# Eight of the 31 taps of a depthwise convolution on GpSimd, with an accumulator of its own

## The chip, the cores and the metric

The kernel runs on one core of one Trainium2 chip. Its engines are TensorE (PE in the profile; PEld its weight loads), VectorE (DVE), ScalarE (ACT), GpSimd (POOL) and SyncE (SP, which issues transfers). The metric is the device time of one execution in microseconds, less being better; the time given is the median of several runs.

## What is computed

One step of a one-layer decoder for a prompt of 1024 tokens and 8 single-token samples. A mixer (window attention beside a convolution branch), a product-key expert layer and a gated side input follow each other:

```python
def conv_branch(glu_hist, dw_w, dw_b, ln_g, ln_b):
    y = lax.conv_general_dilated(glu_hist, dw_w[:, None, :], window_strides=(1,), padding='VALID',
                                 dimension_numbers=('NWC', 'WIO', 'NWC'), feature_group_count=D_CONV)
    y = layernorm(y + dw_b, ln_g, ln_b)
    return jax.nn.silu(y)
...
        h = rmsnorm(xp, norm_mix[i])
        q, k, v, glu = mixer_inputs(h, w_in[i], q_gain[i], k_gain[i])
        att = prompt_window_attention(q, k, v, attn_sinks[i])
        conv_in = jnp.concatenate([jnp.zeros((glu.shape[0], CONV_STATE, D_CONV), glu.dtype), glu], axis=1)
        cvo = conv_branch(conv_in, conv_dw_w[i], conv_dw_b[i], conv_ln_g[i], conv_ln_b[i])
        mixed = jnp.concatenate([att, cvo], axis=-1)
...
        xp = finish(xp, mixed, ...)
```

The convolution has 512 channels (D_CONV), 31 taps per channel, and looks back over 30 tokens. All data are float32.

## The kernel before

The program has two blocks that follow each other: `mixer` (the first 560 us or so) and `experts` (the rest). In each, every engine has a program of its own, written out by hand in order; semaphores tie them. A semaphore's wait stands in the engine's program and holds all that comes after it on that engine.

The mixer goes through the prompt in 8 tiles of 128 tokens (`NT` = 8, `P` = 128), t = 0 to 7, tiles 1 to 5 in a hardware loop; the samples come behind them as a ninth pass. The tiles overlap: while the attention and the convolution of tile t run, TensorE already projects tile t+1. Most on-chip data are views of one SBUF tensor, `arena`, so the profile shows most operands under that name; ZB and TB are the two PSUM tensors.

The convolution works on transposed data: `gluT` holds 4 groups (`CT`) of 128 channels, each over 30 old tokens and 128 new ones. One tap (`conv_tap`, L617) is four VectorE instructions, one per channel group, of 128x128 elements each: tap 0 writes `acc` as product plus bias (`tensor_scalar`, L622); every other tap multiplies a shifted slice of `gluT` by the tap's weight per channel and adds `acc` (`scalar_tensor_tensor`, L624). After each tap VectorE waits on its own semaphore (`steps.link`).

VectorE's program spreads the 31 taps over a tile:

- `first_taps` (L628): 7 taps (`FIRST_TAPS`) of the next tile as soon as `gluT` is copied out of PSUM (L595, `gluT_copied`), after the row norm of the tile after it (L561, L562).
- In `prompt_tile` (L633): the scores with their bias (L639), the maximum (L641 to L644, `m_ready`), the gain of the next tile (L566, `hT_ready`), the residual of the tile before (L615, waits for TensorE's `o_ready`), then 7 taps more (`EARLY_TAPS`), the softmax product (L651 to L653, `p_ready`), the last 17 taps (`conv_done`), the copy of the last 30 tokens to the front of `gluT` (L658), the sums of squares of the next tile's heads (L571, waits for ScalarE's square, L433), the layer norm (L600 to L605), heads and GLU of the next tile (L576 to L591), SiLU (L610).

TensorE per tile (L789): the projection of the next tile in four banks (L736), of which the first two wait for `hT_ready`; then the transposes of the softmax (`p_ready`), the third bank, the attention product (L807), the fourth bank (`z_ready`), the transposes of the convolution's result (`conv_done`, L762), the heads and GLU transposes, the output product in parts (L777), the next scores (L759) and the transposes of the tile after next.

ScalarE takes what TensorE leaves in PSUM: exponentials of the scores (L469), copies, square of the heads (L433).

GpSimd prepares constants, then in the mixer's loop does one copy per tile, behind `m_ready`, which sets one half of the attention bias (L414; read from the next tile's L639 on). After that it waits; in the expert block it issues the gathers (L1078) one by one, each by its own instruction (DMA_INDIRECT), into a ring of 13 row buffers. In that block VectorE does per gathered row a dot product with `HP`, which lies in PSUM (L1327), and between these the ranking of the experts, in which L1292 and L1295 take two tensors in SBUF.

Of the kernel before, what the change touches and what calls it, by code (L numbers as in the profile page):

```python
# [6 lines left out]
ALU = mybir.AluOpType  # L7
# [3 lines left out]
P = 128  # L11
# [8 lines left out]
CONV = D - QW  # L20
CT = CONV // P
TAPS = 31
# [8 lines left out]
ARENA = 52900  # L31
# [88 lines left out]
def carve(arena, start):  # L120

    at = [start]

    def take(*shape):
        size = 1
        for s in shape:
            size *= s
        view = arena[:, at[0]:at[0] + size]
        at[0] += size
        if len(shape) == 2:  # L130
            view = view.rearrange("p (a b) -> p a b", b=shape[1])
        elif len(shape) == 3:
            view = view.rearrange("p (a b c) -> p a b c", b=shape[1], c=shape[2])
        return view
    take.at = at
    return take
# [48 lines left out]
def mixer(nc, ident, eps, norm_cols, arena, x1, x_prompt, x_sample, cache_k, cache_v, state_conv, norm_mix, w_in,  # L185
# [5 lines left out]
    with ExitStack() as ctx:  # L191
        def sem(name):
            return ctx.enter_context(nc.semaphore(name))
# [18 lines left out]
        gluT = take(CT, HIST + P)  # L212
# [5 lines left out]
        acc = take(CT, P)  # L218
# [3 lines left out]
        chan = take(CT, TAPS + 3)  # L222
# [18 lines left out]
        hist = hT.rearrange("p a b -> p (a b)")[:, 0:CT * NB * TAPS].rearrange("p (c b j) -> p c b j", c=CT, b=NB)  # L241
        prod = squares[:, 0:CT * NB * TAPS].rearrange("p (c b j) -> p c b j", c=CT, b=NB)
        assert take.at[0] <= ARENA, take.at[0]
        s_qT = TB[:, 0:QW].rearrange("p (i t) -> p i t", t=P)

        ssq, rms, rstd = stat[:, 0:1], stat[:, 1:2], stat[:, 2:3]
# [26 lines left out]
        gluT_copied = sem("gluT_copied")  # L273
        zero_ready, new_glu_taken = sem("zeros_ready"), sem("new_glu_taken")
        s_probs = qT.rearrange("p i t -> p (i t)")[0:HEADS * NB, 0:SKEYS]
        s_probsT = qT.rearrange("p i t -> p (i t)")[:, 256:256 + HEADS * NB]
        pool_step = sem("pool_step")

        def hold(eng, carrier, s, value):

            eng.wait_ge(s, value)
            eng.sem_inc(carrier, 1)
# [4 lines left out]
        def _(sp):  # L287
# [90 lines left out]
            sp.wait_ge(copied_over, (2 * NB + 1) * 16)  # L378
            sp.wait_ge(outs_stored, 3 * 16)

        @block.gpsimd
        def _(pool):
            steps = Chain(pool, pool_step)
            steps.link(nc.gpsimd.memset(ident[:, :], 0.0))
            nc.gpsimd.affine_select(out=ident[:, :], in_=ident[:, :], compare_op=ALU.not_equal, fill=1.0, base=0,
                                    pattern=[[-1, P]], channel_multiplier=1).then_inc(const_made, 1)
            nc.gpsimd.memset(eps[:, :], EPS).then_inc(const_made, 1)

            nc.gpsimd.memset(kwin[:, 0:P], 0.0).then_inc(window_cleared, 1)
            nc.gpsimd.memset(vwin[:, 0, :], 0.0).then_inc(window_cleared, 1)  # L390
            nc.gpsimd.memset(gluT[:, :, 0:HIST], 0.0).then_inc(window_cleared, 1)

            steps.link(nc.gpsimd.iota(probs[:, 0, :], [[-1, WIN]], base=P, channel_multiplier=1,
                                      allow_small_or_imprecise_dtypes=True))
            for h in range(HEADS):
                last = nc.gpsimd.tensor_scalar(bias[:, h, :], probs[:, 0, :], -2.0 ** (-8.0 * (h + 1) / HEADS), 0.0,
                                               ALU.mult, ALU.add)
            steps.link(last)
            steps.link(nc.gpsimd.affine_select(out=bias[:, :, :], in_=bias[:, :, :], compare_op=ALU.is_ge, fill=NEG, base=P,
                                               pattern=[[0, HEADS], [-1, WIN]], channel_multiplier=1))  # L400
            steps.link(nc.gpsimd.affine_select(out=bias[:, :, :], in_=bias[:, :, :], compare_op=ALU.is_ge, fill=NEG, base=0,
                                               pattern=[[0, HEADS], [1, WIN]], channel_multiplier=-1))
            steps.link(nc.gpsimd.tensor_copy(bias_prev[:, :, :], bias[:, :, 0:P]))
            nc.gpsimd.memset(bias[:, :, 0:P], NEG).then_inc(bias_set, 1)

            steps.link(nc.gpsimd.memset(own[0:HEADS * NB, :], 1.0))
            steps.link(nc.gpsimd.affine_select(out=own[0:HEADS * NB, :], in_=own[0:HEADS * NB, :], compare_op=ALU.is_ge,
                                               fill=0.0, base=0, pattern=[[-HEADS, NB]], channel_multiplier=1))
            steps.link(nc.gpsimd.affine_select(out=own[0:HEADS * NB, :], in_=own[0:HEADS * NB, :], compare_op=ALU.is_ge,
                                               fill=0.0, base=HEADS - 1, pattern=[[HEADS, NB]], channel_multiplier=-1))  # L410
            nc.gpsimd.memset(new_rows[:, :], 0.0).then_inc(const_made, 1)
            with pool.Fori(0, NT) as t:
                hold(pool, pool_on, m_ready, t + 1)
                nc.gpsimd.tensor_copy(bias[:, :, 0:P], bias_prev[:, :, :]).then_inc(bias_set, 1)  # L414
            pool.wait_ge(bias_set, NT + 1)
            nc.gpsimd.memset(q_blocks, 0.0).then_inc(const_made, 1)
            pool.wait_ge(pT_ready, NT)
            nc.gpsimd.memset(probs.rearrange("p a b -> p (a b)")[:, 2 * CONV:2 * CONV + D], 0.0).then_inc(zero_ready, 1)
# [131 lines left out]
                                 ACT.Copy).then_inc(ranking["keysT_copied"], 1)  # L550


        FIRST_TAPS, EARLY_TAPS = 7, 7
        D_FIRST, D_STEPS = 4 + FIRST_TAPS, 42
        TT = nc.vector.tensor_tensor

        @block.vector
        def _(dve):
# [58 lines left out]
            def conv_tap(j):  # L617

                for c in range(CT):
                    src, w = gluT[:, c, j:j + P], chan[:, c, j:j + 1]  # L620
                    if j == 0:
                        last = nc.vector.tensor_scalar(acc[:, c, :], src, w, chan[:, c, TAPS:TAPS + 1], ALU.mult, ALU.add)  # L622
                    else:
                        last = nc.vector.scalar_tensor_tensor(out=acc[:, c, :], in0=src, scalar=w, in1=acc[:, c, :],  # L624
                                                              op0=ALU.mult, op1=ALU.add)
                return last

            def first_taps(t, steps):  # L628
                dve.wait_ge(gluT_copied, t + 1)
                for j in range(FIRST_TAPS):  # L630
                    steps.link(conv_tap(j))

            def prompt_tile(t, next_rows, norm_rows, first=False):  # L633
                steps = Chain(dve, dve_step, t * D_STEPS + D_FIRST)

                dve.wait_ge(s_ready, t + 1)
                dve.wait_ge(bias_set, t + 1)
                flat = probs.rearrange("p h k -> p (h k)")
                steps.link(nc.vector.scalar_tensor_tensor(out=flat, in0=TB[:, :], scalar=HD ** -0.5,  # L639
                                                          in1=bias.rearrange("p h k -> p (h k)"), op0=ALU.mult, op1=ALU.add))  # L640
                steps.link(nc.vector.tensor_reduce(top[:, :], probs[:, :, :], AX.X, ALU.max))  # L641
                steps.link(TT(top[:, :], top[:, :], sinks[:, :], ALU.max))
                steps.link(TT(dsink[:, :], sinks[:, :], top[:, :], ALU.subtract))
                nc.vector.tensor_scalar(ntop[:, :], top[:, :], -1.0, None, ALU.mult).then_inc(m_ready, 1)  # L644
                x_gain(t + 1, next_rows)
                if not first:
                    residual(t - 1, P)
                for j in range(FIRST_TAPS, FIRST_TAPS + EARLY_TAPS):
                    steps.link(conv_tap(j))
                dve.wait_ge(e_ready, t + 1)  # L650
                steps.link(TT(den[:, :], den[:, :], esink[:, :], ALU.add))  # L651
                steps.link(nc.vector.reciprocal(rden[:, :], den[:, :]))
                TT(probs[:, :, :], probs[:, :, :], rden[:, :].unsqueeze(2).to_broadcast([P, HEADS, WIN]), ALU.mult).then_inc(p_ready, 1)  # L653
                for j in range(FIRST_TAPS + EARLY_TAPS, TAPS - 1):
                    steps.link(conv_tap(j))
                conv_tap(TAPS - 1).then_inc(conv_done, 1)

                steps.link(nc.vector.tensor_copy(gluT[:, :, 0:HIST], gluT[:, :, P:P + HIST]))  # L658
                qk_sums(t + 1, next_rows)
                conv_norm(t, P, steps)  # L660
                heads_and_glu(t + 1, next_rows, steps)
                silu(t, P)
                if norm_rows:
                    gluT_copy(t + 1)
                    x_norm(t + 2, norm_rows, steps)
                    first_taps(t + 1, steps)
                assert steps.n == (D_STEPS if norm_rows else D_STEPS - 1 - FIRST_TAPS), steps.n

            steps = Chain(dve, dve_step)
# [960 lines left out]
```

## Time and profile before

| | |
|---|---|
| median of 3 runs | 3370.78 us (3368.08 to 3371.01) |
| profiled execution | 3372.78 us, its span 3371.1 us |
| mean granted TensorE clock | 0.903 |
| busy: TensorE, VectorE, GpSimd, ScalarE | 76%, 78%, 59%, 19% of the span |
| GpSimd busy in the mixer's middle tiles | 1.04 us of 58 |

The span runs from the first to the last instruction of the profiled execution. A clock of 1.0 is 2.4 GHz, 0.5 is 1.2 GHz. Busy shares are averages over two blocks with different limits: the expert block moves 396 GB/s through its gathers, the mixer's middle tiles some 28 GB/s.

### The profile page before, as it was taken

How to read it: one execution, taken by the hardware profiler on the slowest of the kernel's cores; microseconds unless marked ns; L12 is line 12 of the kernel's file. 1: busy time of each engine (PE TensorE's matmuls, PEld its weight loads, DVE VectorE, ACT ScalarE, POOL GpSimd, SP SyncE). 2: the span in 40 equal slices, each digit the busy share in tenths (PEclk: the TensorE clock that was granted, in tenths of full speed). 3: DMA queues.
4: the chain of work that ended last, by engine and by line, in shares of the span. 5: the costliest groups of instructions: out<-in, count | busy, mean ns of one | idle time of the engine just before them, and what ended most of it. 6: DMA issues, size and time to landing. Idle time of an engine off the chain costs nothing.

```text
span 3371.1 us, 27956 instructions
## 1 busy us (share of the span) xinstructions
PE 2566.4 (76%) x7838; PEld 1250.0 (37%) x7838; DVE 2623.5 (78%) x5916; ACT 634.9 (19%) x1411; POOL 1997.2 (59%) x2104
## 2 busy tenths in 40 slices
PE   6898998277778777877787678767867776778768
PEld 3555545134334333433343333333433333333323
DVE  4889894988887878787878887788778877897843
ACT  2332323111111111111111111111111111121101
POOL 1000000677777777777777777777777777777672
PEclk8999998589889898989899989998998899999889
DMA  6010004899999999999999999999999999999994
GB/s 202 19 38 19 31 30 188 319 392 410 411 411 404 411 411 407 405 411 405 403 403 411 407 404 409 411 408 400 405 411 407 400 411 411 405 400 408 408 357 185
DMA packets 318210, 1144.81 MB, mean 340 GB/s; under 512 B 37648, under 2 KB 41360, under 8 KB 317040
## 3 DMA queue, kind: packets, MB, share of 16 engines
q0 software_dynamic: 297216, 1082.26, 80.9%
q1 hardware_dynamic: 20856, 60.93, 5.0%
q8 instruction: 59, 0.97, 0.1%
q14 instruction: 79, 0.65, 0.1%
HBM read 1133.85 MB, written 10.72 MB: 340 GB/s over the span
## 4 chain that ended last, share of the span: by engine, by line
DMA 30%; DVE 18%; POOL 17%; PE 10%; issue 8%; ACT 0%; DVEq 0%; POOLq 0%
DMA arena<-in_peer_v_dram,arena 24%; POOL arena L1078 17%; DVE arena L1327 6%; DMA arena<-in_peer_u_dram,arena 6%; PE VA L1503 6%; PE QB L1537 3%; DVE XP L1339 2%; DVE arena L1257 2%; DVE arena L1254 2%; DVE arena L1261 1%; DVE arena L1292 1%; DVE arena L1295 1%; DVE arena L1296 1%; PE QB L1483 1%; PE QB L1586 0%
## 5 line engine op out<-in xcount | busy, mean ns | idle before, releaser
L1503 PE MATMUL VA<-arena 128*128 128x512 f32 x3032 | 1628.0, 677 | 689.4 <-DMA arena<-in_peer_v_dram,arena 563.4
L1327 DVE CUSTOM_DVE_ANT_0 arena<-arena,HP 128x1024 f32<-128x1024 f32 x1024 | 1231.3, 1219 | 496.5 <-DMA arena<-in_peer_u_dram,arena 492.3
L1078 POOL DMA_INDIRECT arena<-in_peer_u_dram,arena x1032 | 990.5, 960 | 399.1 <-issue 273.5
L1078 POOL DMA_INDIRECT arena<-in_peer_v_dram,arena x1032 | 985.1, 955 | 388.5 <-issue 261.9
L1503 PEld LDWEIGHTS VA<-arena 128*128 128x128 f32 x3032 | 603.7, 214 | 1620.7 <-issue 1300.0
L1151 ACT ACTIVATE arena<-ident,arena 128x128 f32<-128x128 f32 x758 | 279.9, 396 | 1194.9 <-PE VA L1503 1188.2
L1339 DVE SCALAR_TENSOR_TENSOR XP<-arena,XP 128x1024 f32<-128x1024 f32 x258 | 332.0, 1287 | 31.7 <-DMA arena<-in_peer_v_dram,arena 24.5
L1483 PEld LDWEIGHTS QB<-arena 128*128 128x128 f32 x2304 | 268.2, 192 | 34.6 <-issue 34.6
L624 DVE SCALAR_TENSOR_TENSOR arena<-arena 128x128 f32<-128x128 f32 x960 | 273.4, 348 | 7.9
L414 POOL COPY arena<-arena 128x1024 f32<-128x1024 f32 x8 | 8.3, 1042 | 452.9 <-DVE arena L644 452.9
L1483 PE MATMUL QB<-arena 128*128 128x128 f32 x2304 | 268.6, 275 | 2.6 <-PEq L191 2.6
L736 PE MATMUL ZB<-arena 128*128 128x512 f32 (+3 forms) x576 | 226.5, 550 | 11.8 <-DVE arena L566 11.8
L736 PEld LDWEIGHTS ZB<-arena 128*128 128x128 f32 (+1 forms) x576 | 103.4, 182 | 125.6 <-issue 108.3
L777 PE MATMUL ZB<-arena 128*128 128x512 f32 (+1 forms) x288 | 137.6, 630 | 0.0
L1257 DVE FIND_INDEX8 arena<-arena 128x8 uint32<-128x128 f32 (+1 forms) x432 | 135.4, 329 | 0.0
L1537 PE MATMUL QB<-arena 128*128 128x512 f32 (+1 forms) x288 | 131.5, 603 | 1.3 <-DVE arena L1358 1.3
L1254 DVE MAX8 arena<-arena 128x8 f32<-128x128 f32 (+1 forms) x432 | 116.9, 326 | 16.1 <-ACT arena L1128 12.4
L723 PE MATMUL TB<-ident,arena 128*128 128x128 f32 (+5 forms) x270 | 45.5, 317 | 65.7 <-DVE arena L605 24.8
L1327 DVE DVE_READ_ACCUMULATOR2_ANT arena<- 128x1 f32 x1024 | 84.4, 82 | 0.0
L1537 PEld LDWEIGHTS QB<-arena 128*128 128x128 f32 (+1 forms) x288 | 52.4, 183 | 75.2 <-issue 72.5
L777 PEld LDWEIGHTS ZB<-arena 128*128 128x128 f32 (+1 forms) x288 | 53.4, 193 | 69.1 <-issue 69.1
L1121 ACT ACTIVATE arena<-QB 128x512 f32<-128x512 f32 x36 | 21.5, 597 | 281.9 <-PE QB L1483 281.9
(185 smaller groups left out, 1360.4 us busy)
## 6 DMA issues: line engine op xcount, KB each, us to landing
arena<-in_peer_u_dram,arena POOLq DMA_INDIRECT x1032, 11.2
arena<-in_peer_v_dram,arena POOLq DMA_INDIRECT x1032, 11.2
arena<-x SPq DMA_DIRECT2D x17, 512.0 KB, 6.8
arena<-in_x_prompt_dram SPq DMA_DIRECT2D x16, 512.0 KB
arena<-in_peer_wq_dram SPq DMA_DIRECT2D x8, 1024.0 KB, 14.1
arena<-in_w_in_dram SPq DMA_DIRECT2D x8, 896.0 KB, 12.7
x<-arena SPq DMA_DIRECT2D x8, 512.0 KB
arena<-in_w_ple_gate_dram SPq DMA_DIRECT2D x1, 4096.0 KB, 17.2
```

The costliest lines, as they stand in the source:

```text
L624: last = nc.vector.scalar_tensor_tensor(out=acc[:, c, :], in0=src, scalar=w, in1=acc[:, c, :], op0=ALU.mult, op1=ALU.add)
L736: return nc.tensor.matmul(ZB[0:R, cols], hT[:, k, 0:R], win_w[:, k, cols], start=(k == 0), stop=(k == KD - 1))
L777: last = nc.tensor.matmul(ZB[0:R, (first_bank + c) * BANK:(first_bank + c + 1) * BANK], mixedT[:, k, 0:R], wout_w[:, k, c * BANK:(c + 1) * ...
L1078: nc.gpsimd.indirect_dma_start(rows[slot(turn)], None, table, bass.IndirectOffsetOnAxis(ap=index, axis=0)).then_inc(landed[slot(turn)], 16)
L1151: nc.scalar.activation(diag[:, n % DIAGS, :], ident[:, :], ACT.Copy, scale=weights[:, t % 2, k:k + 1]).then_inc(diag_ready, 1)
L1254: last = nc.vector.max(out[:, m, part8], values[:, m, :])
L1257: last = nc.vector.max_index(out_i[:, m, part8], out[:, m, part8], values[:, m, :])
L1327: nc.vector.tensor_tensor_reduce(out=row, in0=row, in1=HP[:, :], scale=1.0, scalar=0.0, op0=ALU.mult, op1=ALU.add, accum_out=dots[:, t % 2 ...
L1339: nc.vector.scalar_tensor_tensor(out=XP[:, :], in0=rows[slot(turn)], scalar=weight, in1=XP[:, :], op0=ALU.mult, op1=ALU.add).then_inc(vd_u ...
L1483: last = nc.tensor.matmul(QB[:, bank + a * P:bank + (a + 1) * P], wq[k][:, m * P:(m + 1) * P], hT[:, k, :], start=(k == 0), stop=(k == KD ...
L1503: last = nc.tensor.matmul(VA[:, c:c + BANK], diag[:, n % DIAGS, :], rows[slot(turn)][:, c:c + BANK], start=v_turn(t, k) == 0, stop=v_turn( ...
L1537: last = nc.tensor.matmul(QB[0:R, c:c + BANK], h3T[:, k, 0:R], w_gate[:, k, c:c + BANK], start=(k == 0), stop=(k == KD - 1))
```

## The change

Taps 0 to 7 leave VectorE. GpSimd does them for all four channel groups at a time: one 128x512 product into `pool_acc` for tap 0, then per tap one product into `pool_prod` and one sum into `pool_acc`, 15 instructions per tile, each waiting for the one before. They start when `gluT_copied` says that the tile's data are there, and stand ahead of the bias copy in GpSimd's loop. VectorE does taps 8 to 30 (the bias goes with tap 8), now in groups of 6, 6 and 11, then waits for GpSimd's `pool_taps` and adds `pool_acc` into `acc` with one 128x512 `tensor_tensor`, which signals `conv_done`. The two new buffers lie at the end of `arena`, which the mixer doesn't use otherwise. The samples' convolution is as before.

```diff
--- before.py
+++ after.py
@@ -241,6 +241,8 @@
         hist = hT.rearrange("p a b -> p (a b)")[:, 0:CT * NB * TAPS].rearrange("p (c b j) -> p c b j", c=CT, b=NB)
         prod = squares[:, 0:CT * NB * TAPS].rearrange("p (c b j) -> p c b j", c=CT, b=NB)
         assert take.at[0] <= ARENA, take.at[0]
+        side = carve(arena, ARENA - 2 * CONV)
+        pool_prod, pool_acc = side(CT, P), side(CT, P)
         s_qT = TB[:, 0:QW].rearrange("p (i t) -> p i t", t=P)
 
         ssq, rms, rstd = stat[:, 0:1], stat[:, 1:2], stat[:, 2:3]
@@ -274,7 +276,7 @@
         zero_ready, new_glu_taken = sem("zeros_ready"), sem("new_glu_taken")
         s_probs = qT.rearrange("p i t -> p (i t)")[0:HEADS * NB, 0:SKEYS]
         s_probsT = qT.rearrange("p i t -> p (i t)")[:, 256:256 + HEADS * NB]
-        pool_step = sem("pool_step")
+        pool_step, pool_taps = sem("pool_step"), sem("pool_taps_done")
 
         def hold(eng, carrier, s, value):
 
@@ -378,6 +380,8 @@
             sp.wait_ge(copied_over, (2 * NB + 1) * 16)
             sp.wait_ge(outs_stored, 3 * 16)
 
+        POOL_TAPS = 8
+
         @block.gpsimd
         def _(pool):
             steps = Chain(pool, pool_step)
@@ -409,7 +413,24 @@
             steps.link(nc.gpsimd.affine_select(out=own[0:HEADS * NB, :], in_=own[0:HEADS * NB, :], compare_op=ALU.is_ge,
                                                fill=0.0, base=HEADS - 1, pattern=[[HEADS, NB]], channel_multiplier=-1))
             nc.gpsimd.memset(new_rows[:, :], 0.0).then_inc(const_made, 1)
+            def early_taps(t, base):
+                on = Chain(pool, pool_step, base)
+                hold(pool, pool_on, gluT_copied, t + 1)
+                for j in range(POOL_TAPS):
+                    src, w = gluT[:, :, j:j + P], chan[:, :, j:j + 1].to_broadcast([P, CT, P])
+                    if j == 0:
+                        on.link(nc.gpsimd.tensor_tensor(pool_acc, src, w, ALU.mult))
+                    else:
+                        on.link(nc.gpsimd.tensor_tensor(pool_prod, src, w, ALU.mult))
+                        last = nc.gpsimd.tensor_tensor(pool_acc, pool_acc, pool_prod, ALU.add)
+                        if j < POOL_TAPS - 1:
+                            on.link(last)
+                last.then_inc(pool_taps, 1)
+                assert on.n == 2 * POOL_TAPS - 2, on.n
+
+            pool.wait_ge(cols_made, 2)
             with pool.Fori(0, NT) as t:
+                early_taps(t, t * (2 * POOL_TAPS - 2) + steps.n)
                 hold(pool, pool_on, m_ready, t + 1)
                 nc.gpsimd.tensor_copy(bias[:, :, 0:P], bias_prev[:, :, :]).then_inc(bias_set, 1)
             pool.wait_ge(bias_set, NT + 1)
@@ -550,8 +571,8 @@
                                  ACT.Copy).then_inc(ranking["keysT_copied"], 1)
 
 
-        FIRST_TAPS, EARLY_TAPS = 7, 7
-        D_FIRST, D_STEPS = 4 + FIRST_TAPS, 42
+        FIRST_TAPS, EARLY_TAPS = 6, 6
+        D_FIRST, D_STEPS = 4 + FIRST_TAPS, 42 - POOL_TAPS + 1
         TT = nc.vector.tensor_tensor
 
         @block.vector
@@ -618,7 +639,7 @@
 
                 for c in range(CT):
                     src, w = gluT[:, c, j:j + P], chan[:, c, j:j + 1]
-                    if j == 0:
+                    if j == POOL_TAPS:
                         last = nc.vector.tensor_scalar(acc[:, c, :], src, w, chan[:, c, TAPS:TAPS + 1], ALU.mult, ALU.add)
                     else:
                         last = nc.vector.scalar_tensor_tensor(out=acc[:, c, :], in0=src, scalar=w, in1=acc[:, c, :],
@@ -627,7 +648,7 @@
 
             def first_taps(t, steps):
                 dve.wait_ge(gluT_copied, t + 1)
-                for j in range(FIRST_TAPS):
+                for j in range(POOL_TAPS, POOL_TAPS + FIRST_TAPS):
                     steps.link(conv_tap(j))
 
             def prompt_tile(t, next_rows, norm_rows, first=False):
@@ -645,15 +666,16 @@
                 x_gain(t + 1, next_rows)
                 if not first:
                     residual(t - 1, P)
-                for j in range(FIRST_TAPS, FIRST_TAPS + EARLY_TAPS):
+                for j in range(POOL_TAPS + FIRST_TAPS, POOL_TAPS + FIRST_TAPS + EARLY_TAPS):
                     steps.link(conv_tap(j))
                 dve.wait_ge(e_ready, t + 1)
                 steps.link(TT(den[:, :], den[:, :], esink[:, :], ALU.add))
                 steps.link(nc.vector.reciprocal(rden[:, :], den[:, :]))
                 TT(probs[:, :, :], probs[:, :, :], rden[:, :].unsqueeze(2).to_broadcast([P, HEADS, WIN]), ALU.mult).then_inc(p_ready, 1)
-                for j in range(FIRST_TAPS + EARLY_TAPS, TAPS - 1):
+                for j in range(POOL_TAPS + FIRST_TAPS + EARLY_TAPS, TAPS):
                     steps.link(conv_tap(j))
-                conv_tap(TAPS - 1).then_inc(conv_done, 1)
+                dve.wait_ge(pool_taps, t + 1)
+                TT(acc[:, :, :], acc[:, :, :], pool_acc, ALU.add).then_inc(conv_done, 1)
 
                 steps.link(nc.vector.tensor_copy(gluT[:, :, 0:HIST], gluT[:, :, P:P + HIST]))
                 qk_sums(t + 1, next_rows)
```

## Rows read from the trace of the kernel before

**Rows 1.** Busy time by stretches; columns us, engines busy, PEclk, DMA share, GB/s.
```profile
286.00:344.00 58.00, 51.50 (x186) 29.24 (x185) 52.40 (x150) 18.88 (x42) 1.04 (x1) 0.94 0.08 27
```

**Rows 2.** VectorE in order of time, 286 to 344 us: start, us, instruction.
```profile
286.55 7.01 DVE L624 SCALAR_TENSOR_TENSOR arena<-arena 128x128 f32<-128x128 f32 x24
...
294.18 2.29 DVE L639 SCALAR_TENSOR_TENSOR arena<-TB,arena 128x2048 f32<-128x2048 f32 x1 [0.62 <-DVE arena L624]
...
299.33 1.23 DVE L566 TENSOR_TENSOR arena<-ZB,norm_cols 128x1024 f32<-128x1024 f32 x1
...
302.02 1.23 DVE L615 TENSOR_TENSOR arena<-ZB,arena 128x1024 f32<-128x1024 f32 x1 [1.46 <-PE ZB L777]
...
303.16 8.18 DVE L624 SCALAR_TENSOR_TENSOR arena<-arena 128x128 f32<-128x128 f32 x28
...
311.82 2.29 DVE L653 TENSOR_TENSOR arena<-arena 128x2048 f32<-128x2048 f32 x1
...
314.03 19.93 DVE L624 SCALAR_TENSOR_TENSOR arena<-arena 128x128 f32<-128x128 f32 x68
...
334.13 0.82 DVE L571 TENSOR_REDUCE arena<-arena 128x10 f32<-128x640 f32 x1
```

**Rows 3.** TensorE in order of time, the same tile; in brackets idle before.
```profile
301.72 13.90 PE L736 MATMUL ZB<-arena 128*128 128x512 f32 x32
...
315.45 1.91 PE L723 MATMUL TB<-ident,arena 128*128 128x128 f32 x16
...
327.42 3.72 PE L736 MATMUL ZB<-arena 128*128 128x256 f32 x16
...
334.01 0.66 PE L723 MATMUL TB<-ident,arena 128*128 128x128 f32 x4 [2.87 <-DVE arena L624]
```

**Rows 4.** Who waited for whom in the mixer: total us, times, longest.
```profile
PEld TB L723 <- DVE arena L624: 22.6, 7, 3.3
```

**Rows 5.** Groups of the mixer: busy us, mean ns of one, idle before.
```profile
L414 POOL COPY arena<-arena 128x1024 f32<-128x1024 f32 x8 | 8.3, 1042 | 452.9 <-DVE arena L644 452.9
...
L610 DVE TENSOR_TENSOR arena<-arena 128x512 f32<-128x512 f32 x8 | 5.5, 693 | 12.6 <-ACT arena L453 12.6
...
L396 POOL TENSOR_SCALAR arena<-arena 128x256 f32<-128x256 f32 x8 | 3.1, 406 | 0.3
```

**Rows 6.** Tile 0 in order of time, TensorE and then VectorE.
```profile
67.82 16.64 PE L736 MATMUL ZB<-arena 128*128 128x512 f32 x32 [10.53 <-DVE arena L566]
...
96.26 3.72 PE L736 MATMUL ZB<-arena 128*128 128x256 f32 x16
...
100.82 0.82 DVE L571 TENSOR_REDUCE arena<-arena 128x10 f32<-128x640 f32 x1 [2.21 <-ACT arena L433]
```

**Rows 7.** VectorE and GpSimd in the expert block, in order of time.
```profile
613.01 1.22 DVE L1327 CUSTOM_DVE_ANT_0 arena<-arena,HP 128x1024 f32<-128x1024 f32 x1
613.07 0.94 POOL L1078 DMA_INDIRECT arena<-in_peer_u_dram,arena  x1 [0.30 <-issue]
...
618.05 1.04 POOL L1078 DMA_INDIRECT arena<-in_peer_u_dram,arena  x1 [0.30 <-issue]
...
1702.21 0.69 DVE L1292 TENSOR_TENSOR arena<-arena 128x512 f32<-128x512 f32 x1
1702.94 0.69 DVE L1295 TENSOR_TENSOR arena<-arena 128x512 f32<-128x512 f32 x1
...
1702.27 1.45 POOL L1078 DMA_INDIRECT arena<-in_peer_v_dram,arena  x1 [0.30 <-issue]
...
3042.30 0.74 DVE L1295 TENSOR_TENSOR arena<-arena 128x512 f32<-128x512 f32 x1
...
3042.32 0.94 POOL L1078 DMA_INDIRECT arena<-in_peer_u_dram,arena  x1 [0.30 <-issue]
...
3188.06 1.06 POOL L1078 DMA_INDIRECT arena<-in_peer_v_dram,arena  x1 [0.30 <-issue]
```

**Rows 8.** TensorE alone by stretches of tile 0: us, busy, PEclk, DMA, GB/s.
```profile
67.80:70.80 3.00, 2.98 (x4) 0.50 0.00 0
```

## The prediction

> **What bounds the kernel now.** I read the busy table by stretches first, then VectorE and TensorE in order of time over one tile of the mixer, then who waited for whom, and last the expert stage for places where VectorE and GpSimd are active together. The mixer takes about the first 560 us of the 3371 us span; the change touches nothing behind it, so what the mixer gains or loses moves the whole expert stage by as much. In a middle tile of the mixer VectorE is busy 52.4 of 58 us and TensorE 51.5 of 58 [rows 1]: the reader is to see two engines that are both nearly full, so that relief on one soon meets the other. The tile from 286 to 344 us shows where each waits. VectorE does the first taps, then scores, maximum, gain and residual, then more taps, the softmax product and the last 17 taps without a pause [rows 2]. TensorE waits for VectorE's last tap only 2.87 us, at 334.01, having been free since 327.42 + 3.72 = 331.14 [rows 3]; that wait occurs in seven tiles of eight [rows 4]. Elsewhere the slack between the two is small. The gain L566 ends at 299.33 + 1.23 = 300.56 and the projection that needs it starts at 301.72, straight after other matmuls: slack 1.16. The softmax product ends at 311.82 + 2.29 = 314.11, TensorE wants it at 315.45: slack 1.34 [rows 2, 3].
>
> **What the change removes and adds, on VectorE.** 68 instructions of a tap took 19.93 us [rows 2], 0.293 each, a tap of four 1.17. Eight taps are 9.38 us per tile. The new sum is one 128x512 product-like instruction with both inputs in arena, as L610: 0.69 us [rows 5]. Net 8.69 us per tile, 69.5 us over eight tiles, if VectorE alone set the end.
>
> It does not. With one tap less in the first group (6 for 7), VectorE reaches the scores 1.17 us earlier, but L615 still waits for TensorE's product until 302.02. With one less in the second group the softmax product ends at 312.94; then come 11 taps, 44 x 0.293 = 12.9, and the sum 0.69: the convolution is done at 326.5. TensorE is free only at 331.14, so 4.6 us of the relief is slack. What follows then hangs on TensorE: its last projection, ScalarE's square of it, the sums L571. Tile 0 shows this order already: there the projection ends at 96.26 + 3.72 = 99.98 and L571 starts at 100.82 after waiting for ScalarE, 0.84 later [rows 6]. In the tile shown L571 would start at 331.14 + 0.84 = 331.98 and not 334.13: 2.15 us per tile, in seven tiles 15.1; tile 0, where TensorE stood 10.53 us until the gain [rows 6], wins the one tap, 1.2. So with everything on GpSimd hidden the change is worth 16 us.
>
> **What GpSimd's work costs.** It is 15 instructions of 128x512 per tile, eight products and seven sums, each waiting for the one before, from the copy of gluT (L595) on. No row shows a GpSimd instruction with two tensor inputs. Nearest: its copy of 1024 elements per partition, 1.04 us, and its 256-element multiplication, 0.41 [rows 5]. The line through these two gives 0.62 for 512, the lower end, if both inputs come in together; twice the copy, 2.08, is the upper end. I take 1.04, since two inputs of 512 are as many elements read as the copy's. 15 x 1.04 = 15.6 us, and the softmax maximum and the wait on the sum come later than that: GpSimd itself is in time, and its copy into bias (L414), now queued behind the taps, is next needed one tile later.
>
> A page has its own price: the Trainium skill, GPSIMD Engine Reference, section 3.1, gives 4497 ns for a tensor_tensor of 2048 float32; a quarter, 1.12 us, is my estimate from it, and by it the forecast would be about 10 us higher.
>
> The open price is what these instructions do to VectorE's, and the expert stage tells. A gather on GpSimd takes 0.94 us as a rule [rows 7]. At 1702.27 one took 1.45, 0.51 more: VectorE had just started L1292, which reads two tensors in SBUF, and the gather went on at 1702.78, when that was about over (1702.21 + 0.69 = 1702.90), ahead of the next such instruction at 1702.94. At 613.07 one started inside L1327, whose second input lies in PSUM, and took its 0.94 [rows 7]. Going through the stage in order of time I counted 41 gathers that began inside an L1295 (two SBUF inputs): 40 of them, from 618.05 to 3188.06, took over 1.0 us; of 784 that began inside an L1327 none did. So a two-input VectorE instruction shuts GpSimd's read out until it ends. The one of the 41 that kept its 0.94, at 3042.32, came just as its L1295 started, and there L1295 took 0.74 for 0.69 [rows 7]: VectorE was held, but a gather reads one index per partition, so the hold is short. A GpSimd instruction that streams 1024 elements beside VectorE's two-input instructions has no row. Bounds: nothing, or all of its 1.04 us. I take all, as the nearest rows show waiting for the whole instruction, and a waiting gather getting in at the next boundary.
>
> The Trainium skill, SBUF — State Buffer, section "Who interferes with whom", says the same of both directions: a VectorE instruction with two SBUF inputs and a GpSimd instruction that reads SBUF exclude each other, and whichever comes second stands still until the first is done. The trace agrees for GpSimd behind VectorE; for VectorE behind a long GpSimd instruction no row here shows it. By that rule the change costs what the next paragraph sums; without it, it gains the 16 us.
>
> **The sum.** A tap's instruction has two SBUF inputs (gluT and acc). After gluT is copied VectorE does L562 and the 24 instructions of six taps, 25 in a row; GpSimd's 15 start at the same moment and go in between, one each. VectorE's first group then takes 15.6 us more, less the tap that moved, 1.17: the gain L566 ends 14.4 later. TensorE has 1.16 of slack, so its projection starts 13.27 us late, and it stands idle for that. What comes then hides: the residual finds its product ready, and softmax product and convolution are done before TensorE asks (about 326.0 against 328.7, 339.6 against 344.4). The 2.15 us come off. The idle also costs clock: in tile 0, after 10.53 us of idle, the first 3 us of the projection ran at a granted 0.50, the lower level (1.2 GHz) [rows 8], and the 32 matmuls took 16.64 us for 13.90 [rows 3, 6], 2.74 more; I add that. Per tile 13.27 - 2.15 + 2.74 = 13.9, for seven tiles 97; tile 0, with no slack on TensorE and its low clock paid already, 14.4. Together 111 us on the profiled execution's own 3372.8, which is 2 us above the median of the runs and 1.7 above its span: 3484, and on the median's footing 3481.
>
> **Rivals.**
> 1. *GpSimd gets in only where VectorE pauses.* The four instructions of a tap overlap; only between taps does VectorE wait for itself. Then six GpSimd instructions fall into the first taps (6.2 us lost; 6.2 - 1.17 - 1.16 = 3.9 us of stall), the rest runs under scores, maximum and gain, 294 to 303 us, which read PSUM or one input. Per tile 3.9 - 2.15 = 1.8, times seven 12, tile 0 5: 3390. For it: they follow each other at 0.293 us with no pause that the rows show. Against: the gather of 1702 got in at the first boundary.
> 2. *No lasting hindrance: faster.* Had GpSimd's reads streamed beside VectorE's, or cost VectorE under 2.3 us in the first group (1.16 of slack and the tap moved), the 16 us are kept: 3357 or 3355. It decides at 2.3 us of loss per tile; above some 4.5 us the change is slower. Against it the 40 of 41 and the one that held VectorE; for it, that this one held it for 0.05 us alone.
> 3. *The full 69.5 us*: 3301. It needs TensorE to follow a shorter tile, and TensorE's own work is 51.5 of 58 us with a chain behind it; I give it almost nothing.
>
> **How the numbers follow.** The full exchange one for one has 0.6, rival 1 0.16, rival 2 and 3 together 0.16, a result near zero (loss in VectorE about as large as the gain) 0.05, something longer than my high end 0.03. Within the first, an instruction of 0.62 us gives stalls of 7.0 and some 40 to 60 us, 3413 to 3431; one of 1.4 gives 5.4 us more per tile, 3524; 2.08 would give over 3600, which I leave out. The range from 3365 to 3530 leaves out rivals 2 and 3 and the longest; the likeliest case's own is 3415 to 3530. About 0.2% is what a measurement of this kernel can tell from no change: faster 0.16, same 0.06, slower 0.78.
>
> **What would show it.** Right: the first taps of a tile (24 instructions) stretch from about 7 to over 20 us, single ones over 1 us, while GpSimd's 15 run beside them; TensorE waits on the gain in every tile, some 13 us, and a granted clock near 0.5 follows; the wait of 2.87 us for the last tap is gone. Wrong: the taps keep 0.29 us and GpSimd's products stretch instead (rival 2), or the GpSimd instructions bunch under the scores and the maximum (rival 1), or VectorE waits ahead of the new sum, which would mean that a GpSimd instruction costs over 2 us.

## The result, and the profile after

The change makes the kernel slower: median 3462.29 us (3461.18 to 3466.65, 5 runs) against 3370.78 (3368.08 to 3371.25, 5 runs); the ratio is 1.0277, 95% interval 1.0265 to 1.0288. The forecast was 3481, with a range from 3365 to 3530. The profiled execution took 3462.29 us, its span is 3460.6; against the profiled 3372.78 of before that is 89.5 us more. One execution of run 2 below took 6239 us, the other four 3355 to 3360; its ratio is made from these four.

Lines move by 21 to 22 in the changed kernel (a tap is L643 and L645, the gain L587, the residual L636, the gathers L1100). First VectorE and GpSimd in order of time over a middle tile: start, duration, instruction, in brackets the idle time before it and who ended it. These rows answer to [rows 2] and [rows 5].

```profile
329.10 0.68 DVE L616 COPY arena<-ZB 128x512 f32<-128x512 f32 x1
...
330.55 4.66 DVE L643 TENSOR_SCALAR arena<-arena 128x128 f32<-128x128 f32 x4
335.25 16.32 DVE L645 SCALAR_TENSOR_TENSOR arena<-arena 128x128 f32<-128x128 f32 x20
352.15 2.29 DVE L660 SCALAR_TENSOR_TENSOR arena<-TB,arena 128x2048 f32<-128x2048 f32 x1 [0.58 <-DVE arena L645]
...
357.30 1.23 DVE L587 TENSOR_TENSOR arena<-ZB,norm_cols 128x1024 f32<-128x1024 f32 x1
...
359.58 7.00 DVE L645 SCALAR_TENSOR_TENSOR arena<-arena 128x128 f32<-128x128 f32 x24
...
369.26 12.88 DVE L645 SCALAR_TENSOR_TENSOR arena<-arena 128x128 f32<-128x128 f32 x44
382.18 0.69 DVE L678 TENSOR_TENSOR arena<-arena 128x512 f32<-128x512 f32 x1
...
391.70 0.82 DVE L592 TENSOR_REDUCE arena<-arena 128x10 f32<-128x640 f32 x1 [8.69 <-ACT arena L454]
```

```profile
329.96 1.58 POOL L422 TENSOR_TENSOR arena<-arena 128x512 f32<-128x512 f32 x1 [40.73 <-DVE arena L616]
331.62 1.05 POOL L424 TENSOR_TENSOR arena<-arena 128x512 f32<-128x512 f32 x1
332.75 1.26 POOL L425 TENSOR_TENSOR arena<-arena 128x512 f32<-128x512 f32 x1
...
347.55 1.26 POOL L425 TENSOR_TENSOR arena<-arena 128x512 f32<-128x512 f32 x1
```

The reader is to see the first six taps, 24 instructions that take 7.0 us when nothing is beside them: here they run from 330.55 to 335.25 + 16.32 = 351.57, 21.0 us. In the same time GpSimd does its 15 instructions, 329.96 to 347.55 + 1.26 = 348.81. As soon as GpSimd is done with its reading, VectorE has its old pace again: the second group takes 7.00 for 24 instructions, the third 12.88 for 44. The sum L678 follows the last tap without a wait.

A closer look at the first of them, the same view over narrower stretches, shows single instructions:

```profile
330.55 1.07 DVE L643 TENSOR_SCALAR arena<-arena 128x128 f32<-128x128 f32 x1
...
332.67 1.42 DVE L643 TENSOR_SCALAR arena<-arena 128x128 f32<-128x128 f32 x1
...
335.25 1.37 DVE L645 SCALAR_TENSOR_TENSOR arena<-arena 128x128 f32<-128x128 f32 x1
...
348.88 0.34 DVE L645 SCALAR_TENSOR_TENSOR arena<-arena 128x128 f32<-128x128 f32 x1
```

A 128x128 instruction that lasted 0.35 us (one every 0.29, since they overlap) now lasts up to 1.42. Of the 24, the first 15 last 1.07 to 1.42, one beside each of GpSimd's 15 instructions, and end 0.08 to 0.15 us after it: the one that starts at 332.67 ends at 334.09, the GpSimd sum beside it at 332.75 + 1.26 = 334.01. The last nine, from 348.88 on, when GpSimd is done, last 0.34 or 0.35 again. So one VectorE instruction gets done per GpSimd instruction.

TensorE in the same tile, and who waited for whom in the mixer (total us, times, longest), against [rows 3], [rows 4] and [rows 6]:

```profile
358.58 16.74 PE L758 MATMUL ZB<-arena 128*128 128x512 f32 x32 [11.51 <-DVE arena L587]
...
394.92 1.11 PE L745 MATMUL TB<-ident,arena 128*128 128x128 f32 x4 [3.63 <-DVE arena L626]
```

```profile
PE ZB L758 <- DVE arena L587: 99.6, 9, 21.7
DVE arena L592 <- ACT arena L454: 94.4, 9, 28.0
```

TensorE stands 11.51 us until the gain is there, in place of coming straight from other matmuls; over the mixer these waits add up to 99.6 us, 21.7 of them in tile 0, where it was 10.53 before. After the stall the 32 matmuls take 16.74 us for 13.90. The 2.87 us that it waited for the last tap are gone; now VectorE waits, 8.69 us, for ScalarE's square behind TensorE's last projection. The granted clock, TensorE alone by stretches (us, busy, PEclk, DMA share, GB/s), as in [rows 8]:

```profile
340.10:347.10 7.00, 6.98 (x17) 1.00 0.00 0
358.60:361.60 3.00, 3.00 (x4) 0.50 0.32 128
361.60:364.60 3.00, 3.00 (x5) 0.58 0.38 135
```

Before the stall it is the full 2.4 GHz (1.00), after it 1.2 GHz (0.50) for 3 us and part of the next 3.

The ledger of this tile: from one L616 to the next is 399.61 - 329.10 = 70.51 us, before (L595) it was 58.11 (342.05 - 283.94). The 12.4 us between are 11.51 of stall, 2.84 of clock, less 2.87 for the wait that is gone, plus 0.95, since the wait ahead of the layer norm's transposes (394.92) grew from 2.68 to 3.63 when the sums L592 came to stand behind ScalarE. This tile is one of the longer ones. The seven steps from one L616 to the next are 10.2 to 12.5 us longer than before, 11.4 on average, and the clock's part differs: behind the stalls of tiles 1 to 6 the 32 matmuls take 15.45 to 15.63 us in three tiles and 16.67 to 16.93 in the other three. The mixer's last residual starts at 652.02 in place of 559.20, 92.8 us later; the rest of the span is 3 us shorter, which I did not follow up.

### The profile page after: what moved, and what is told of

Its sections match the earlier page's. It is cut to its first block, busy times and chain, and to the rows that moved or that the text cites. A ratio compares the mean times of both kernels' runs of the same rounds, so it can differ in the third digit from the quotient of the medians.

```text
span 3460.6 us, 27921 instructions
## 1 busy us (share of the span) xinstructions
PE 2604.1 (75%) x7838; PEld 1268.2 (37%) x7838; DVE 2667.1 (77%) x5668; ACT 634.5 (18%) x1411; POOL 2130.3 (62%) x2224
## 4 chain that ended last, share of the span: by engine, by line
DMA 30%; DVE 17%; POOL 16%; PE 11%; issue 7%; ACT 0%; DVEq 0%; POOLq 0%; ACTq 0%
DMA arena<-in_peer_v_dram,arena 23%; POOL arena L1100 16%; PE VA L1525 7%; DMA arena<-in_peer_u_dram,arena 6%; DVE arena L1349 6%; PE QB L1559 3%; DVE arena L1279 2%; DVE XP L1361 2%; DVE arena L1276 2%; DVE arena L1283 1%; DVE arena L1314 1%; DVE arena L1317 1%; DVE arena L1318 1%; PE QB L1608 0%; DMA arena<-sample_choices 0%
## 5 line engine op out<-in xcount | busy, mean ns | idle before, releaser
L1525 PE MATMUL VA<-arena 128*128 128x512 f32 x3032 | 1645.8, 685 | 666.8 <-DMA arena<-in_peer_v_dram,arena 544.1
L1100 POOL DMA_INDIRECT arena<-in_peer_u_dram,arena x1032 | 986.4, 956 | 398.2 <-issue 274.0
L1100 POOL DMA_INDIRECT arena<-in_peer_v_dram,arena x1032 | 980.6, 950 | 394.6 <-issue 266.6
L1525 PEld LDWEIGHTS VA<-arena 128*128 128x128 f32 x3032 | 613.0, 217 | 1604.4 <-issue 1320.2
L758 PE MATMUL ZB<-arena 128*128 128x512 f32 (+3 forms) x576 | 242.3, 580 | 99.6 <-DVE arena L587 99.6
L645 DVE SCALAR_TENSOR_TENSOR arena<-arena 128x128 f32<-128x128 f32 x704 | 282.3, 463 | 5.6
L422 POOL TENSOR_TENSOR arena<-arena 128x512 f32<-128x512 f32 x8 | 12.2, 1528 | 327.9 <-DVE arena L616 327.9
L1276 DVE MAX8 arena<-arena 128x8 f32<-128x128 f32 (+1 forms) x432 | 116.9, 326 | 16.1 <-ACT arena L1150 12.4
L592 DVE TENSOR_REDUCE arena<-arena 128x10 f32<-128x640 f32 (+1 forms) x9 | 7.4, 818 | 94.4 <-ACT arena L454 94.4
```

What stands on the lines that cost most here:

```text
L758: return nc.tensor.matmul(ZB[0:R, cols], hT[:, k, 0:R], win_w[:, k, cols], start=(k == 0), stop=(k == KD - 1))
L1100: nc.gpsimd.indirect_dma_start(rows[slot(turn)], None, table, bass.IndirectOffsetOnAxis(ap=index, axis=0)).then_inc(landed[slot(turn)], 16)
L1276: last = nc.vector.max(out[:, m, part8], values[:, m, :])
L1525: last = nc.tensor.matmul(VA[:, c:c + BANK], diag[:, n % DIAGS, :], rows[slot(turn)][:, c:c + BANK], start=v_turn(t, k) == 0, stop=v_turn( ...
```

## The experiments

Theory: a GpSimd instruction that reads SBUF keeps out VectorE's two-input instructions while it reads, TensorE passes the delay on, and the relief alone is worth 16 us and no more. The rivals stand with each run. Four kernels ran beside each other and beside the kernel before (3370.08), then four more (before 3369.4).

**1. The relief alone.** GpSimd's work is taken out, VectorE's program stays that of the change; the result lacks taps 0 to 7.

```diff
+            steps.link(nc.gpsimd.memset(pool_acc, 0.0))
             def early_taps(t, base):
                 hold(pool, pool_on, gluT_copied, t + 1)
-                for j in range(POOL_TAPS):
...
-                last.then_inc(pool_taps, 1)
+                pool.sem_inc(pool_taps, 1)
```

> VectorE's program is that of the change (23 taps, the wait, the sum), but GpSimd does none of its 15 instructions per tile: it zeroes the accumulator once and signals. So taps 0 to 7 are left out of the result. My theory (GpSimd's reads hold VectorE; the relief itself is capped by TensorE): 16 us faster than before, 3350 to 3361. If the loss came from the regrouping, the new wait or the sum: it stays near 3460. If VectorE alone set the end: the full 69.5 us, near 3301.

Measured: 3355.24 us, ratio 0.9956 (0.9939 to 0.9972): 14.8 us faster, forecast 16. In order of time on VectorE, a middle tile:

```profile
333.90 5.84 DVE L635 SCALAR_TENSOR_TENSOR arena<-arena 128x128 f32<-128x128 f32 x20
...
350.70 1.23 DVE L626 TENSOR_TENSOR arena<-ZB,arena 128x1024 f32<-128x1024 f32 x1 [4.00 <-PE ZB L789]
...
380.67 0.82 DVE L582 TENSOR_REDUCE arena<-arena 128x10 f32<-128x640 f32 x1 [5.39 <-ACT arena L444]
```

The 20 two-input instructions of the first taps take 5.84 us here and 16.32 in the change; only GpSimd's work lies between the two. So regrouping, wait and sum show no cost. VectorE waits 4.00 us for the residual's product and 5.39 for ScalarE behind the projection: TensorE sets the pace, and the 69.5 us of VectorE's relief are not to be had.

**2. GpSimd writes, and reads nothing.** Zeros into both buffers, 15 times per tile (the tile loop written out).

```diff
-                for j in range(POOL_TAPS):
...
+                for j in range(2 * POOL_TAPS - 2):
+                    on.link(nc.gpsimd.memset(pool_both, 0.0))
+                nc.gpsimd.memset(pool_both, 0.0).then_inc(pool_taps, 1)
```

> In place of the 15 products and sums GpSimd writes zeros 15 times over its two buffers (1024 elements per partition, some 0.95 us each, as its memset in the profile of before), each waiting for the one before, started at the same moment; taps 0 to 7 are left out. My theory (it is the reads that hold VectorE's two-input instructions): VectorE's two-input taps keep 0.29 us; only the four instructions of its first tap and the row norm, fast one-input forms, could be held; 3355 to 3385. Rival (any GpSimd instruction beside VectorE holds it): as the change, 3440 to 3470.

Measured: ratio 0.9962 (0.9946 to 0.9978), as fast as run 1, with GpSimd busy for 15.6 us per tile beside the taps:

```profile
278.74 1.55 DVE L576 TENSOR_SCALAR arena<-arena 128x1024 f32<-128x1024 f32 x1
280.21 2.15 DVE L636 TENSOR_SCALAR arena<-arena 128x128 f32<-128x128 f32 x4
282.39 5.84 DVE L638 SCALAR_TENSOR_TENSOR arena<-arena 128x128 f32<-128x128 f32 x20
...
278.79 14.55 POOL L421 MEMSET arena<- 128x1024 f32 x14 [38.70 <-DVE arena L609]
293.40 0.95 POOL L422 MEMSET arena<- 128x1024 f32 x1
```

The same two instructions in the kernel before:

```profile
284.73 0.75 DVE L562 TENSOR_SCALAR arena<-arena 128x1024 f32<-128x1024 f32 x1
285.40 1.11 DVE L622 TENSOR_SCALAR arena<-arena 128x128 f32<-128x128 f32 x4
```

The two-input taps keep their 5.84 us. The two one-input forms ahead of them are held; "fast" they are called here because 1024 elements took 0.75 us in one where the two-input gain takes 1.23. The row norm L576 takes 1.55 for 0.75, the four instructions of the first tap 2.15 for 1.11. That is 1.8 us, less than the 1.16 + 1.17 that the gain has to spare. So it isn't any GpSimd instruction: those that only write leave VectorE's two-input instructions alone, although they follow each other by the same semaphores.

**3. GpSimd copies: one input.** The 15 instructions become copies of 1024 elements per partition (again written out; taps 0 to 7 are lacking).

```diff
+                for j in range(2 * POOL_TAPS - 2):
+                    on.link(nc.gpsimd.tensor_copy(pool_copy, pool_both))
+                nc.gpsimd.tensor_copy(pool_copy, pool_both).then_inc(pool_taps, 1)
```

> In place of the 15 products and sums GpSimd copies 1024 elements per partition 15 times (one input, 1.04 us each), started at the same moment; taps 0 to 7 are left out. My theory (any GpSimd instruction that reads SBUF holds VectorE's two-input ones while it reads): VectorE loses some 13 to 15 us in its first group, 3440 to 3465. Rival (only GpSimd instructions with two inputs do): VectorE keeps its pace, near 3355.

Measured: 3447.53 us, ratio 1.0230 (1.0213 to 1.0247). VectorE and GpSimd in order of time:

```profile
324.82 4.38 DVE L639 TENSOR_SCALAR arena<-arena 128x128 f32<-128x128 f32 x4
329.23 14.78 DVE L641 SCALAR_TENSOR_TENSOR arena<-arena 128x128 f32<-128x128 f32 x20
...
324.21 15.94 POOL L424 COPY arena<-arena 128x1024 f32<-128x1024 f32 x14 [41.56 <-DVE arena L612]
```

The first taps run from 324.82 to 344.01, 12.2 us more than alone, a little less than the 13 to 15 expected. One input that is read is enough. It need not be the taps' data either: the copies read GpSimd's own two buffers, not `gluT`.

**4. Half as many elements.** The same 15 instructions over two of the four channel groups.

```diff
-                    src, w = gluT[:, :, j:j + P], chan[:, :, j:j + 1].to_broadcast([P, CT, P])
+                    src, w = gluT[:, 0:2, j:j + P], chan[:, 0:2, j:j + 1].to_broadcast([P, 2, P])
```

> The same 15 products and sums, but on two of the four channel groups (256 elements); for the other two groups taps 0 to 7 are left out. My theory (the hold lasts as long as the reading): instructions of some 0.6 us, VectorE loses 6.5 to 7.5 us in the first group for 14, the stall of TensorE falls to 4 or 5 us, 3388 to 3415. Rival (a fixed price per GpSimd instruction, whatever its size): near 3460.

Measured: 3400.06 us, ratio 1.0088 (1.0071 to 1.0105). Products 0.62 us and sums 0.72; TensorE in order of time, and its clock by stretches:

```profile
302.71 2.83 DVE L645 TENSOR_SCALAR arena<-arena 128x128 f32<-128x128 f32 x4
305.58 10.94 DVE L647 SCALAR_TENSOR_TENSOR arena<-arena 128x128 f32<-128x128 f32 x20
...
323.53 15.60 PE L760 MATMUL ZB<-arena 128*128 128x512 f32 x32 [3.94 <-DVE arena L589]
```

```profile
312.60:319.50 6.90, 6.90 (x18) 1.00 0.00 0
323.60:326.60 3.00, 3.00 (x4) 0.50 0.34 137
```

The first taps take 2.83 + 10.94, from 302.71 to 316.52, 6.8 us more than alone in place of 14.0: the hold follows the length of the reading. The stall is 3.94 us. It costs clock too: 0.50 in the first 3 us, 15.60 us for 13.90.

**5. Four taps, started as in the change.**

```diff
-        POOL_TAPS = 8
+        POOL_TAPS = 4
-        FIRST_TAPS, EARLY_TAPS = 6, 6
+        FIRST_TAPS, EARLY_TAPS = 7, 7
```

> As the change, with four taps on GpSimd in place of eight: 7 instructions per tile, started as in the change when gluT is copied; VectorE does 27 taps in groups of 7, 7 and 13. My theory (every GpSimd instruction holds VectorE's taps for about 1 us, and the first group has 1.2 us of slack): some 6 us lost in the first group, TensorE's stall 4 to 5 us, a little of its clock: 3390 to 3416. Rival (four taps are few enough for GpSimd to be hidden): 3355.

Measured: 3410.99 us, ratio 1.0124 (1.0108 to 1.0139). Seven GpSimd instructions, the first again waiting for the row norm; the 28 VectorE instructions take 4.67 + 9.98 us for 8.1, TensorE stalls 5.23 us and then runs 16.45 for 13.90:

```profile
305.94 4.67 DVE L643 TENSOR_SCALAR arena<-arena 128x128 f32<-128x128 f32 x4
310.64 9.98 DVE L645 SCALAR_TENSOR_TENSOR arena<-arena 128x128 f32<-128x128 f32 x24
...
327.63 16.45 PE L758 MATMUL ZB<-arena 128*128 128x512 f32 x32 [5.23 <-DVE arena L587]
```

**6. The same four taps, moved in time.** VectorE's program is that of run 5. GpSimd's first four instructions wait for the end of VectorE's first taps, the other three for the maximum.

```diff
-                hold(pool, pool_on, gluT_copied, t + 1)
+                pool.wait_ge(gluT_copied, t + 1)
+                hold(pool, pool_on, dve_step, t * D_STEPS + D_FIRST)
...
+                        if done == 4:
+                            hold(pool, pool_on, m_ready, t + 1)
```

> The same seven GpSimd instructions as four_early, the same VectorE program, but moved in time: the first four wait until VectorE has finished its first taps, so that they stand beside the scores and the maximum (one SBUF input each), and the other three wait for the maximum, so that they stand beside the gain, the wait for the residual's product and the residual (one SBUF input each). My theory (only two-input and fast one-input VectorE instructions are held): none of the hold is left, the scores and the maximum keep 2.29 us, and the relief that TensorE allows comes through: 3352 to 3360. Rival (a reading GpSimd instruction slows any VectorE instruction beside it): as four_early, 3390 or more.

Measured: 3357.7 us, ratio 0.9966 (0.9954 to 0.9978): faster than both kernels. VectorE, GpSimd and TensorE in order of time:

```profile
289.51 2.29 DVE L665 SCALAR_TENSOR_TENSOR arena<-TB,arena 128x2048 f32<-128x2048 f32 x1 [0.58 <-DVE arena L650]
291.84 2.29 DVE L667 TENSOR_REDUCE arena<-arena 128x8 f32<-128x2048 f32 x1
...
294.66 1.23 DVE L592 TENSOR_TENSOR arena<-ZB,norm_cols 128x1024 f32<-128x1024 f32 x1
298.81 1.23 DVE L641 TENSOR_TENSOR arena<-ZB,arena 128x1024 f32<-128x1024 f32 x1 [2.92 <-PE ZB L804]
...
338.87 6.23 DVE L650 SCALAR_TENSOR_TENSOR arena<-arena 128x128 f32<-128x128 f32 x21
...
289.11 2.18 POOL L431 TENSOR_TENSOR arena<-arena 128x512 f32<-128x512 f32 x2 [44.84 <-DVE arena L650]
291.36 1.27 POOL L429 TENSOR_TENSOR arena<-arena 128x512 f32<-128x512 f32 x1
292.71 1.05 POOL L431 TENSOR_TENSOR arena<-arena 128x512 f32<-128x512 f32 x1
294.90 1.27 POOL L429 TENSOR_TENSOR arena<-arena 128x512 f32<-128x512 f32 x1 [1.14 <-DVE arena L670]
...
298.58 1.05 POOL L442 COPY arena<-arena 128x1024 f32<-128x1024 f32 x1
...
298.51 13.90 PE L763 MATMUL ZB<-arena 128*128 128x512 f32 x32
```

The scores L665 and the maximum L667 keep 2.29 us with GpSimd's products and sums beside them, the gain L592 its 1.23; the taps run at 0.29 each; the projection follows its predecessors without a stall and takes 13.90. Between runs 5 and 6 lie 53 us, and no difference but when GpSimd's instructions start. GpSimd's own instructions take 1.05 and 1.27 here too, so beside the taps (1.05 and 1.26) it lost next to nothing; VectorE paid.

**7. Three taps, moved likewise** (`POOL_TAPS = 3`, the rest as run 6).

> As four_gated with three taps, five instructions (four, then one). The relief of VectorE is 3 x 1.17 - 0.69 = 2.8 us per tile, which is still more than the 2.15 us that TensorE's side lets through: my theory gives the same time as four_gated within 3 us. If the relief counted in full, each tap less would cost 1.17 x 8 = 9 us.

Measured: 3358.57 us, ratio 0.9968 (0.9956 to 0.9980), 0.9 us from run 6. So a tap less on GpSimd costs far less than the 9 us of its full relief, as it should where TensorE sets the end.

**8. All eight taps, moved likewise** (`POOL_TAPS = 8`, groups of 6, 6 and 11).

> All eight taps of the change, with the gates of four_gated: four instructions beside scores and maximum, eleven from the maximum on. My theory: about seven of these eleven and the bias copy meet the second group of taps and hold it by some 7 to 8 us; the slack ahead of the softmax product is about 3.6 us without them, so TensorE stalls there some 4 to 6 us and not 11.5 ahead of the projection: 3390 to 3415. Rival (the loss hangs on the 15 instructions and not on where they stand): 3460.

Measured: 3408.76 us, ratio 1.0117 (1.0101 to 1.0132). The same 15 instructions cost 39 us here and 91.5 in the change, each against the kernel before that ran beside it:

```profile
305.55 5.84 DVE L650 SCALAR_TENSOR_TENSOR arena<-arena 128x128 f32<-128x128 f32 x20
...
322.87 14.00 DVE L650 SCALAR_TENSOR_TENSOR arena<-arena 128x128 f32<-128x128 f32 x24
...
321.44 13.90 PE L763 MATMUL ZB<-arena 128*128 128x512 f32 x32
339.70 3.42 PE L750 MATMUL TB<-ident,arena 128*128 128x128 f32 x16 [4.37 <-DVE arena L679]
```

The first taps and the projection are free; the second group takes 14.00 us for 7.00, and TensorE stalls 4.37 us ahead of the softmax's transposes, which then run 3.42 us for 1.91.

## Why the prediction was right

- **The cap on the relief.** Forecast 16 us with all of GpSimd hidden; run 1 gave 14.8. The 69.5 us of rival 3 fall.
- **GpSimd's price.** Forecast 1.04 us per instruction; products take 1.05, sums 1.26, with 0.08 between two of them: 18.85 us from the first start to the last end (329.96 to 348.81) against 15.6. The forecast took a sum of two full tensors to cost no more than a product. GpSimd was in time, as forecast.
- **The hold.** That GpSimd's long reads keep VectorE out had no row before. Now it has: 7.0 us become 21.0, runs 2 to 4 tie it to reading and to its length, run 6 to what VectorE does meanwhile. The exchange is one for one even inside a tap, where VectorE waits for nothing of its own (four instructions of L643 in 4.66 us), so rival 1 falls. Rival 2 falls with it.
- **The size of the hold** is the term that was off: 15.6 us forecast, 14.0 measured (21.0 - 7.0). All 15 GpSimd instructions held VectorE; the first too, though it had itself waited for the row norm L583 (1.58 us for 1.05). The size follows from the exchange: GpSimd's instructions end 1.23 us apart (331.54 to 348.81, 14 steps), and in each step VectorE gets one instruction done, worth 0.29. 15 x (1.23 - 0.29) is 14.1. The same sum gives 12.2, 6.9 and 6.6 for runs 3 to 5 (steps of 1.10, 0.75 and 1.23; 15, 15 and 7 instructions); measured were 12.2, 6.8 and 6.6. So the forecast missed twice: it took the step as 1.04, and it added all of it, although VectorE's own 0.29 falls into the step. That the two misses nearly cancel is luck.
- **Stall and clock.** Forecast 13.27 us of stall, measured 11.51; with the measured hold the forecast's own slack (1.17 and 1.16) gives 11.67. Of clock 2.74; 2.84 in the tile shown, but 1.6 to 1.7 in three of the six. For the wait that goes I took off 2.15; the ledger has 2.87 less 0.95, 1.9. So the tile shown grew by 12.4 against 13.9, the average step by 11.4; in tile 0 the maximum was done 12.2 later (L665 starts at 78.70, L644 before at 66.47), forecast 14.4. The mixer's 92.8 are 1.4 ahead of the first L616, 79.9 in the seven steps and 11.5 behind the last; forecast were 111, of which the hold alone was some 12 to 13 too many (8 tiles of 1.5 to 1.6).
- **The range** held, as did the likeliest case's own (3415 to 3530). In rival 1 I priced a stall of 3.9 us without clock; run 4, with stalls of 3.2 to 4.3 us in tiles 1 to 6, shows that it would have cost 1.7 to 3.1 us per tile more.
- **The count of gathers.** 929 gathers begin inside an L1327, not the 784 of the prediction, and two of them took over 1.0 us (1.45 and 1.43). Both began in its last 0.02 us, with an instruction of two SBUF inputs (L1280) right behind, so they fit the reading. The 40 of 41 stand.

The rule that the prediction weighed, from the Trainium skill, SBUF — State Buffer, "Who interferes with whom", is borne out in both directions by this case: GpSimd stands behind VectorE's two-input instructions (the gather at 1702.27 in [rows 7], 1.45 us for 0.94) and they behind GpSimd's reads (runs 3 and 4, 12.2 and 6.8 us of hold); an instruction with one SBUF input is not held (run 6: 2.29 and 1.23 us kept), nor a two-input one by writes alone (run 2: 5.84 kept). One thing differs: a held instruction of VectorE lasts 0.35 us by itself and ended only 0.08 to 0.15 us after GpSimd's, so part of its own work falls inside GpSimd's recorded time. The estimate of 1.12 us from the Trainium skill, GPSIMD Engine Reference, section 3.1, lies between the product's 1.05 and the sum's 1.26.

What stays open: at which point of a GpSimd instruction VectorE gets its own 0.29 us done, why the clock's share differs from tile to tile, and whether it could be saved with the stall in place; the clock was read from traces alone.

## What to carry to other kernels

Before moving elementwise work from VectorE to GpSimd, list what VectorE runs beside it: instructions with two SBUF inputs, and the fast forms with one, get one done per GpSimd instruction that reads; those with an operand in PSUM, or one input outside the fast forms, keep their pace (run 6). So it is the start time that decides (runs 5 and 6, 53 us apart with the same instructions). Look next at who waits for the held instructions: here a hold of 14 us became a stall of another engine, with its clock on top. And price the relief by the second-fullest engine first: three or four taps gave 10.8 and 11.7 us, all eight with GpSimd's work left out (run 1) 14.8.

## What the runs showed of the hardware

- GpSimd and VectorE exchange instructions one for one when both are queued, also inside a run of VectorE instructions without waits: 15 VectorE instructions held by 15 of GpSimd in the change, 7 by 7 in run 5. GpSimd keeps its pace (1.05 and 1.26 us beside the taps, 1.05 and 1.27 in run 6); VectorE loses GpSimd's step less its own 0.29.
- A GpSimd sum of two full 128x512 tensors takes 1.26 us, a product with a weight repeated along the row 1.05, on as many elements.
- GpSimd's writes hold VectorE's fast one-input forms: 0.75 became 1.55 and 1.11 became 2.15 in run 2. Its reads hold the second of these too: 4.66 for 1.11 in the change.
- In run 4 the granted clock was 1.00 ahead of a stall of 3.94 us and 0.50 in the first 3 us behind it.
